# Seven block products for the latent queries of heads 4 to 15, and four reorderings, in a one-core diffusion step

## The chip, the core and the metric

One core of a Trainium2 chip runs the whole step as one program. The metric is the device time of that program in microseconds (us). The engines are TensorE (PE, with its weight loads shown apart as PEld), VectorE (DVE), ScalarE (ACT), GpSimd (POOL) and SyncE (SP), which issues most of the transfers.

## What is computed

One layer over 128 context tokens and 256 latent tokens of width 2048, in fp32. Cut to what matters:

```python
shift1, scale1, gate1, shift2, scale2, gate2 = split(silu(cond) @ w_ada + b_ada, 6)   # for c and for c_ctx
h = rms_norm(x) * (1 + scale1) + shift1
proj = h @ w_in            # q 16 heads x 128 | k, v 4 heads x 128 | hyena 3 x 1024 | two gates x 2048
q, k = rms_norm per head;  rotary positions on latent tokens
y_attn = softmax(q k^T / sqrt(128)) v @ w_attn_o     # latent: own keys + 128 cached; context: own keys
y_hy = (x0 * (long_conv(x1 * v, filter) )) @ w_hy_o
m = (sigmoid(gate_attn) * y_attn + sigmoid(gate_hyena) * y_hy) @ w_out
x = x + gate1 * rms_norm(m);  h = rms_norm(x) * (1 + scale2) + shift2
each of 16 experts takes its top tokens by router affinity: (silu(h w_gate) * (h w_up)) @ w_down, times affinity
x = x + gate2 * rms_norm(sum over experts)
```

## The kernel before

Activations stay on chip; every weight is read once. `hT` (in tile RB) holds h transposed: 16 groups of 128 channels by 384 tokens, the 128 context tokens first. Weights come through `ring`, four slots of 2 MB (or eight pieces of 1 MB for the experts), in an order written out by hand on SP: before each load, `slot_free` (L489) waits on the semaphore that says that the slot's last reader is done. There is no planner; each engine has its own instruction list, and semaphores tie the lists together.

By the trace the stages are: adaLN columns and Hyena filters to 135 us; the Hyena projections, already as seven block products of a 2 x 2 blocking (Strassen), to 320; keys, values and queries to 610; the heads to 913; the remaining gate and projection pairs to 1208; the output projection to 1380; router and selection to 1400; the 16 experts (25.2 MB of weights each) to 2335.

**Keys, values and queries.** Six blocks of 512 columns, in the order keys, values, then queries of heads 0 to 3, 4 to 7, 8 to 11 and 12 to 15 (i = 0 to 5). Each goes through `tokens` (L712): two loads of half the channels each, and for each half three groups of 8 matmuls, one per tile of 128 tokens. After each group `beside_qkv` (L939) slips in other PE work (transposes of keys, `queries(0)`, the adaLN sums of block 14). ACT copies finished groups out of PSUM (`evict`, L1682). On DVE stand meanwhile the adaLN steps of blocks 14 and 15 (`ada_steps_of`, L2247: two instructions of L2184 for one k, and a fold of L2227 and L2229 after the sixteenth), the Hyena output, `qk_norm` (L2394: squares, root on POOL by `head_roots`, rotation) for each group of four heads, and forms of hT and of the Hyena output (u_s1 to u_s4, h_s4).

**Heads.** For each head t PE runs `attend(t - 1)`, at t = 4, 8 and 12 `ada_sums(15 + t // 4)` (L688, which wait for DVE's fold), `scores(t)`, four or three products of a gate pair p = t // 2 (`gate_units`, L1051), `probabilities(t)`, `queries(t + 1)` and products of the projections (`proj_units`, L1079). Product 2 of a gate pair waits for `pair_weights(p)` (L2499) of DVE and for its forms of hT. DVE runs `maxima`, `normalise`, `third_gate`, `fourth_gate`, `proj_weights` (L2531), `fourth_proj`, `merge`, and adaLN steps in between: `STEPS` says how many in which head, (2, 4, 4, 6) and then 4 in each.

**After the heads.** `gate_pair` and `proj_pair` (L1139, L1168) take the rest; their second sums are DVE's L2599. The output projection runs four column blocks q: for each, `context_half` (L1232), then `broadcast_gates` (L1199) for q < 2, then `out_units(q, 0, 4)`, a second broadcast, and `out_units(q, 4, 7)`. DVE's `gate_rows` (L2784) reads each broadcast and makes the diagonals for the next.

**Experts.** A piece is 1 MB, 24 to an expert. `HOMES` lists where each piece of experts 0 to 2 goes: 17 homes, of which eight are the ring and nine lie in the tiles RC, RE and RB, whose tenants (accumulator `facc`, selection matrices, router weights) leave at different times. `first_expert` (L581) issues them with the waits for those tenants, `piece_free` waits for the release of a home by an earlier piece. Later experts use the ring alone.

Of the kernel before, what the change touches and what calls it, by code (L numbers as in the profile page):

```python
# [76 lines left out]
def build(nc, x_prompt, x_sample, cache_k, cache_v, cols, w_ada, w_in, qk_g, w_attn_o, f1_w, f_vec, f2_w,  # L77
# [3 lines left out]
    with ctx:  # L81
# [6 lines left out]
        def view(t, off, *dims):  # L88
# [21 lines left out]
        homes = [pieces[:, j, :] for j in range(8)] + [view(RC, j * 2 * FF, 2 * FF) for j in range(3)] + \  # L110
            [view(RE, j, 2 * FF) for j in (8192, 10240, 6144)] + [view(RB, j * 2 * FF, 2 * FF) for j in range(3)]
# [17 lines left out]
        selG, sel_cur = view(RB, 0, MT, NE // 2, P), view(RB, 3072, MT, P)  # L129
        ye = view(RB, 4096, 4, NC_)  # L130
# [8 lines left out]
        facc = view(RC, 0, MT, D)  # L139
# [17 lines left out]
        wr_amp = view(RE, 6144, 2, KT, 32)  # L157
        wr_shift = view(RE, 7168, 2, KT, NE)
        wr_sum, b_row = view(RE, 7680, 2 * NE), view(RE, 7712, 2, NE)
# [20 lines left out]
        o_s1, o_s2, o_s3, o_s4 = (view(RE, j * 1536, HK, TH) for j in range(4))  # L180
        g_w1, g_w2, g_w4 = (view(RA, j * 1024, HK, P) for j in range(3))
# [50 lines left out]
        MODS_AT = 384  # L232

# [53 lines left out]
        IN_HEADS = 3 * len(PAIRS)  # L287
# [39 lines left out]
        HEAD_SUMS = [("hyena", s_, c_) for s_ in PAIRS for c_ in (11, 22, 12)]  # L327
        for p_ in range(KT // 2):
# [20 lines left out]
        def by_unit(n):  # L349

            return N_GH <= n < N_GA and not from_ada(n) or N_WO <= n < N_WO + 6
# [22 lines left out]
        RING, SUMS, ROWS, SELS, OUTS = [0, 1, 2, 3, 4, 5, 6, 7], [8, 9, 10], [11, 12, 13], [14, 15], [16]  # L374
        HOMES = RING + SUMS + ROWS + SELS + OUTS + RING + SUMS + ROWS + SELS + RING + ROWS + RING + ROWS + RING + ROWS[:1] + RING
# [5 lines left out]
        def sem_of(home):  # L381

            return home if home < 8 else min(8 + (home - 8) // 2, 11)
# [29 lines left out]
        def _(sp):  # L413
# [135 lines left out]
            for c in range(4):  # L549
                for h in range(2):  # L550
                    half_block(N_WO + 2 * c + h, w_out, h, c)
# [23 lines left out]
            def load_piece(e, q, home):  # L575
                if q < 16:
                    sp.dma_start(homes[home], gate_piece(w_up if q % 2 else w_gate, e, q // 2)).then_inc(piece_in[sem_of(home)], 16)
                else:
                    sp.dma_start(homes[home], down_piece(e, q - 16)).then_inc(piece_in[sem_of(home)], 16)

            def first_expert():  # L581
                for q in range(PIECES):
                    if q < 8:
                        slot_free(N_EX + q // 2)
                    elif q == 11:
                        sp.wait_ge(wo_mul, 16)
                    elif q == 13:
                        sp.wait_ge(lg_sub, 1)
                    elif q == 14:
                        sp.wait_ge(lg_mm, MT)  # L590
                    elif q >= 17:
                        piece_free(*behind(0, q))
                    load_piece(0, q, home_of(0, q))

            def early_expert(e):
                for q in range(PIECES):
                    piece_free(*behind(e, q))
                    load_piece(e, q, home_of(e, q))
# [42 lines left out]

            first_expert()
# [14 lines left out]
        def _(pe):  # L657
# [281 lines left out]
            def beside_qkv(p):  # L939
# [45 lines left out]
                elif p < 20:  # L985
                    inverse(p - 12)
                elif p == 24:
# [4 lines left out]
                elif p == 25:  # L992
                    keys(1, 4)
                    ada_sums(14)
# [5 lines left out]
                elif p == 34:  # L1000
                    pe.wait_ge(at_kT, 4)
                    queries(0)

            for i in range(6):
# [46 lines left out]
            def gate_units(p, j0, j1):  # L1051

                n, w = gate_at(p), weights_of(p)
                for j in range(j0, j1):
# [7 lines left out]
                    elif j == 2:  # L1062
                        pe.wait_ge(forms, 2)
# [4 lines left out]
                    elif j == 4:  # L1068
                        pe.wait_ge(forms, 3)
# [38 lines left out]
            pe.wait_ge(qkv_raw, 18)  # L1108
            for t in range(KT):
                p = t // 2  # L1110
                if t > 0:
                    attend(t - 1)
                    if t % 4 == 0:
                        ada_sums(15 + t // 4, to=MODS_AT)
# [7 lines left out]
                else:  # L1122
                    gate_units(p, 4 if p else 5, 7)
                probabilities(t)
# [43 lines left out]
            def proj_pair(p):  # L1168
# [12 lines left out]
                pe.wait_ge(forms, 4)  # L1181
# [38 lines left out]
            def tile_logits(i):  # L1220
# [5 lines left out]
                for k in range(KT):  # L1226
                    g = k % 4
                    last = mm(bank(2, P, m * P, p0=32 * g, p1=32 * g + 32), wr_amp[:, min(m, 1), k, :],
                              hT[:, k, m * P:(m + 1) * P], start=k < 4, stop=k >= KT - 4)
# [18 lines left out]
            def out_units(q, j0, j1):  # L1248
# [11 lines left out]
                for j in range(j0, j1):  # L1260
# [12 lines left out]
                    elif j == 2:  # L1273
                        pe.wait_ge(forms, 5)
# [21 lines left out]
            for q in range(3):  # L1296
# [3 lines left out]
                context_half(q, 1)  # L1300
                if q < 2:
# [5 lines left out]
                out_units(q, 0, 4)  # L1307
# [77 lines left out]
            def expert(e, pair=None, turn=None, at=3, rest=None, gates=False):  # L1385
# [9 lines left out]
                def landing(q):  # L1395
                    pe.wait_ge(piece_in[sem_of(home_of(at, q))], (e - at) * 48 + 16 * loads_of(at, q))
# [81 lines left out]
            def last_two():  # L1478
# [3 lines left out]
                def landing(q):  # L1482
                    pe.wait_ge(piece_in[q % 8], (e - 3) * 48 + 16 * (loads_of(3, 0) + q // 8))
# [85 lines left out]
        def _(act):  # L1569
# [121 lines left out]

            def query_copy(h):
# [8 lines left out]
            for i in range(6):  # L1701
# [12 lines left out]
                if i == 3:  # L1714
                    act.wait_ge(yh_done, 8)
                    act.dma_start(kcN, cache_k).then_inc(cache_in, 16)
                    act.dma_start(vcN, cache_v).then_inc(cache_in, 16)
# [1453 lines left out]
```

## Time and profile before

| | us |
|---|---|
| median of three runs | 2357.31 |
| lowest and highest of them | 2355.85, 2359.18 |
| the profiled execution | 2359.29 |
| its span, first to last instruction | 2357.5 |
| PE busy in the span | 2209.2 (94%) |
| DVE busy | 1086.6 (46%) |
| ACT busy | 319.1 (14%) |
| POOL busy | 122.3 (5%) |
| bytes moved | 645.47 MB, mean 274 GB/s |

A row of the timeline is a run of like instructions on one engine: start, time, engine, line of the kernel, operation, tile written <- tiles read, shape, and the count after x; in brackets stands the idle time before it and what ended that. fp32 matmuls are recorded in two passes, so 8 matmuls show as x16. PEclk is the granted clock as a share of full speed.

### The profile page before, as it was taken

How to read it: one execution, taken by the hardware profiler on the slowest of the kernel's cores; microseconds unless marked ns; L12 is line 12 of the kernel's file. 1: busy time of each engine (PE TensorE's matmuls, PEld its weight loads, DVE VectorE, ACT ScalarE, POOL GpSimd, SP SyncE). 2: the span in 40 equal slices, each digit the busy share in tenths (PEclk: the TensorE clock that was granted, in tenths of full speed). 3: DMA queues.
4: the chain of work that ended last, by engine and by line, in shares of the span. 5: the costliest groups of instructions: out<-in, count | busy, mean ns of one | idle time of the engine just before them, and what ended most of it. 6: DMA issues, size and time to landing. Idle time of an engine off the chain costs nothing.

```text
span 2357.5 us, 26790 instructions
## 1 busy us (share of the span) xinstructions
PE 2209.2 (94%) x10616; PEld 1383.2 (59%) x10616; DVE 1086.6 (46%) x1770; ACT 319.1 (14%) x757; POOL 122.3 (5%) x130
## 2 busy tenths in 40 slices
PE   6999999999989999999999989999998888889886
PEld 3489964544779999999977753333332222222223
DVE  5188997647678778676663441110101010102114
ACT  3011110000223332001000021011110000000002
POOL 0011100000111121000000000100000000000000
PEclk9999999999999999999999999999999999999999
DMA  9965563443534354545452379999999999999997
GB/s 385 379 240 190 196 223 117 147 147 116 179 108 155 131 179 143 179 143 190 165 201 101 114 284 376 408 421 421 421 421 421 421 423 421 422 421 421 421 413 284
DMA packets 210292, 645.47 MB, mean 274 GB/s; under 512 B 10502, under 2 KB 80648, under 8 KB 161928
## 3 DMA queue, kind: packets, MB, share of 16 engines
q1 hardware_dynamic: 206248, 637.67, 70.0%
q10 hardware_dynamic: 3936, 6.27, 0.7%
q8 instruction: 78, 1.28, 0.2%
q14 instruction: 30, 0.25, 0.0%
HBM read 640.24 MB, written 3.67 MB: 273 GB/s over the span
## 4 chain that ended last, share of the span: by engine, by line
PE 74%; DMA 17%; DVE 4%; DVEq 2%; issue 1%; SPq 1%; ACT 1%; ACTq 0%; POOL 0%
PE PS L849 26%; DMA ring<-in_w_up 15%; PE PS L720 11%; PE PS L1457 9%; PE PS L1418 8%; PE PS L1256 4%; PE PS L1241 2%; PE PS L709 2%; PE PS L1382 1%; DMA ring<-in_w_down 1%; DMA ring<-in_w_ada 1%; PE PS L1495 1%; DVE RG L2986 1%; PE PS L1036 1%; PE PS L1360 1%
## 5 line engine op out<-in xcount | busy, mean ns | idle before, releaser
L1418 PE MATMUL PS<-ring,RF 128*48 128x512 f32 x1568 | 363.2, 597 | 62.1 <-DMA ring<-in_w_up 60.4
L2184 DVE SCALAR_TENSOR_TENSOR RG<-ring,SM,RG 128x512 f32<-128x512 f32 x450 | 330.6, 773 | 15.9 <-issue 0.6
L1418 PEld LDWEIGHTS PS<-ring,RF 128*48 128x48 f32 x1568 | 108.6, 123 | 300.0 <-issue 300.0
L720 PE MATMUL PS<-ring,RB 128*128 128x512 f32 x576 | 251.8, 593 | 0.0
L849 PE MATMUL PS<-RB,ring 128*128 128x192 f32 x1376 | 233.5, 327 | 0.2
L849 PEld LDWEIGHTS PS<-RB,ring 128*128 128x128 f32 x1376 | 226.1, 191 | 5.3 <-ACT RE L1661 0.8
L2981 DVE TENSOR_TENSOR RC<-RC,PS 128x512 f32<-128x512 f32 x84 | 56.4, 685 | 363.7 <-PE PS L1382 363.4
L1457 PE MATMUL PS<-ring,RF 128*48 128x512 f32 x864 | 194.7, 609 | 2.9 <-DVE RF L2990 2.9
L720 PEld LDWEIGHTS PS<-ring,RB 128*128 128x128 f32 x576 | 108.3, 190 | 127.6 <-issue 127.2
L2986 DVE TENSOR_TENSOR RG<-RF,PS 48x512 f32<-48x512 f32 x32 | 22.1, 690 | 307.3 <-ACT RF L1903 272.8
L1457 PEld LDWEIGHTS PS<-ring,RF 128*48 128x48 f32 x864 | 58.9, 126 | 133.6 <-issue 132.4
L849 PE MATMUL PS<-RE,ring 128*128 128x192 f32 x768 | 130.1, 326 | 0.0
L849 PEld LDWEIGHTS PS<-RE,ring 128*128 128x128 f32 x768 | 124.9, 190 | 0.1
L1382 PE MATMUL PS<-RB,RF 112*128 112x512 f32 x168 | 84.2, 624 | 0.0
L849 PE MATMUL PS<-XX,RF 128*128 128x192 f32 x480 | 82.1, 326 | 0.0
L849 PEld LDWEIGHTS PS<-XX,RF 128*128 128x128 f32 x480 | 78.7, 190 | 0.0
L1903 ACT ACTIVATE RF<-PS 48x512 f32<-48x512 f32 x28 | 16.5, 590 | 444.3 <-PE PS L1418 412.7
L1495 PE MATMUL PS<-ring,RF 128*48 128x512 f32 x256 | 57.6, 595 | 9.8 <-DMA ring<-in_w_up 9.8
L1914 ACT ACTIVATE RB<-PS 48x512 f32<-48x512 f32 x56 | 33.1, 591 | 221.5 <-PE PS L1457 220.8
L1382 PEld LDWEIGHTS PS<-RB,RF 112*128 112x128 f32 x168 | 28.6, 190 | 49.3 <-issue 43.2
L1241 PE MATMUL PS<-ring,RC 128*128 128x512 f32 x128 | 56.0, 593 | 0.0
L2050 POOL COPY RF<-RE 128x768 f32<-128x768 f32 (+1 forms) x15 | 12.4, 827 | 809.9 <-PE PS L1418 688.2
(414 smaller groups left out, 2639.9 us busy)
## 6 DMA issues: line engine op xcount, KB each, us to landing
ring<-in_w_down SPq DMA_DIRECT2D x124, 1024.0 KB, 14.2
ring<-in_w_gate SPq DMA_DIRECT2D x118, 1024.0 KB, 13.0
ring<-in_w_up SPq DMA_DIRECT2D x118, 1024.0 KB, 14.5
ring<-in_w_ada SPq DMA_DIRECT2D x48, 2048.0 KB, 9.1
ring<-in_w_in SPq DMA_DIRECT2D x38, 2048.0 KB, 8.9
ring<-in_w_attn_o SPq DMA_DIRECT2D x8, 2048.0 KB, 8.5
ring<-in_w_out SPq DMA_DIRECT2D x8, 2048.0 KB, 8.6
ring<-in_w_hy_o SPq DMA_DIRECT2D x4, 2048.0 KB, 9.8
```

What stands on the lines that cost most here:

```text
L709: last = mm(bank(c, T), w[:, c * P:(c + 1) * P], hT[:, k, :], start=k == 0, stop=k == KT - 1)
L720: last = mm(bank(b0 + m), lhs[:, h * HK + k, m * P:(m + 1) * P], ring[:, (n + h) % 4, k, :], start=(h == 0 and k == 0), stop=(h == 1 and k ...
L849: last = mm(bank(b, TH), w(k), x(k), start=start and k == 0, stop=k == kn - 1, skip_group_check=not start)
L1241: last = mm(bank(2 + q % 2), mixT[:, h * HK + k, 0:P], ring[:, n % 4, k, :], start=h == 0 and k == 0, stop=h == 1 and k == HK - 1)
L1256: last = mm(bank(b, 2 * P), x(k), w(k), start=start and k == 0, stop=k == HK - 1, skip_group_check=not start)
L1382: mm(bank(4 + n % 3), s_cur[0:64 + SLOTS, m * P:(m + 1) * P], ye[0:64 + SLOTS, 2 * i + u, :], start=True, stop=True).then_inc(e_sc, 1)
L1418: last = mm(bank(n, p0=64 * u, p1=64 * u + SLOTS), xeT[:, 0, kk, :] if first else x_cur[:, kk, :], homes[home_of(at, 2 * i + u)][:, k * FF ...
L1457: last = mm(bank(2 + i, p0=64 * u, p1=64 * u + SLOTS), hTe[:, k, :], homes[home_of(at, 16 + k)][:, (2 * i + u) * NC_:(2 * i + u + 1) * NC_ ...
L1495: last = mm(bank(n, p0=64 * u, p1=64 * u + SLOTS), x_cur[:, kk, :], pieces[:, (q + u) % 8, k * FF + n * NC_:k * FF + (n + 1) * NC_], start ...
L2184: last = stt(out=acc[c], in0=w, scalar=cond[:, kk, c:c + 1], in1=acc[c], op0=ALU.mult, op1=ALU.add)
L2981: tt(facc[:, m, q], facc[:, m, q], bank(4 + n % 3), ALU.add).then_inc(e_acc, 1)
L2986: tt(h_s[0:SLOTS, n, :], act_s[0:SLOTS, :], bank(n, p0=64, p1=64 + SLOTS), ALU.mult).then_inc(e_h, 1)
```

## The change

It has five parts.

1. Blocks i = 3, 4 and 5 (heads 4 to 15): the context tile stays a plain product (`qkv_context`), and the 256 latent tokens go by seven products of 8 matmuls of 128x256 (`qkv_units`). ACT copies each product out (`context_rows`, `latent_rows`), POOL adds three parts for each block (`add_rows`), DVE makes sums of the weights (`qkv_weights`, `third_qkv`, `fourth_qkv`, four sums of 128x2048 for each block) and four forms of hT (q_s1 to q_s4). The ring slots of these blocks are free after product 4 (first half) and product 6 (second half). `ada_sums(14)` comes two places earlier.
2. Head stage: `ada_sums` of t = 4, 8, 12 go behind the gate products of t = 5, 9, 13; `STEPS` and DVE's `read_block` follow, and `proj_weights` of these heads moves to the next one.
3. Output projection: the first two products of q = 0 come ahead of the first broadcast, and `add_out(0, 11)` ahead of `gate_rows`.
4. Expert prefetch: an eighteenth home (in XX) and another order; `facc` changes place with the selection matrices, the router's weights and its transposed rows move, and one piece is loaded among the loads of w_out.
5. The counts and semaphores that follow from these.

```diff
+        homes = [pieces[:, j, :] for j in range(8)] + [view(RB, j * 2 * FF, 2 * FF) for j in (0, 2, 1)] + \
+            [view(RE, j, 2 * FF) for j in (10240, 8192, 6144)] + [view(RC, j * 2 * FF, 2 * FF) for j in range(3)] + \
+            [view(XX, 0, 2 * FF)]
...
+            if n < N_GH:
+                return unit_at("qkv", (n - N_QKV) // 4, 6 if n % 4 else 4)
...
+            for c in range(4):
+                for h in range(2):
+                    half_block(N_WO + 2 * c + h, w_out, h, c)
+                if c == 1:
+                    sp.wait_ge(blocks_used, by_pe(N_WO - 2))
+                    load_piece(0, 0, home_of(0, 0))
...
+            def qkv_context(i, h):
...
+                for k in range(HK):
+                    last = mm(bank(0), hT[:, h * HK + k, 0:P], ring[:, n % 4, k, :],
+                              start=h == 0 and k == 0, stop=h == 1 and k == HK - 1)
...
+                    if j == 0:
+                        last = part(b, lambda k: hT[:, k, P:2 * P], lambda k: wa[:, k, lo], True)
...
+                    elif j == 2:
+                        pe.wait_ge(forms, 2)
+                        pe.wait_ge(unit_weights, w + 1)
+                        last = part(b, lambda k: q_s2[:, k, :], lambda k: q_t2[:, k, :], False)
...
+                    elif j == 4:
+                        pe.wait_ge(forms, 3)
+                        pe.wait_ge(unit_weights, w + 2)
+                        last = part(b, lambda k: q_s3[:, k, :], lambda k: wa[:, k, hi], False)
...
+                    else:
+                        pe.wait_ge(unit_weights, w + 3)
+                        last = part(b, lambda k: hT[:, HK + k, 2 * P:T], lambda k: wb[:, k, lo], False)
...
+            for i in SEVEN:
+                qkv_context(i, 0)
+                beside_qkv(6 * i)
+                qkv_context(i, 1)
+                beside_qkv(6 * i + 1)
+                for r, (j0, j1) in enumerate(((0, 2), (2, 4), (4, 6), (6, 7))):
+                    qkv_units(i, j0, j1)
+                    beside_qkv(6 * i + 2 + r)
...
-                    if t % 4 == 0:
-                        ada_sums(15 + t // 4, to=MODS_AT)
...
+                    if t > 4 and t % 4 == 1:
+                        ada_sums(15 + t // 4, to=MODS_AT)
...
+                if q == 0:
+                    out_units(0, 0, 2)
...
-                out_units(q, 0, 4)
+                out_units(q, 0 if q else 2, 4)
...
+            for i in SEVEN:
+                for c in (11, 22, 12):
+                    add_rows(i, c)
+                if i < 5:
+                    head_roots(i - 1)
...
+                tt(q_t1, wa[:, :, 2 * P:NC_], wa[:, :, 0:2 * P], ALU.subtract)
+                dve.drain()
+                tt(q_t2, wb[:, :, 2 * P:NC_], q_t1, ALU.subtract).then_inc(unit_weights, 1)
...
+                dve.wait_ge(unit, unit_at("qkv", i, 1))
+                dve.drain()
+                tt(wb[:, :, 0:2 * P], wb[:, :, 0:2 * P], q_t2, ALU.subtract).then_inc(unit_weights, 1)
...
+            qkv_weights(5)
+            third_qkv(5)
+            fourth_qkv(5)
             ada_steps_of(15, HK, KT)
-            qk_norm(3, 12)
+            dve.wait_ge(unit, unit_at("qkv", 5, 3))
+            tt(h_s4, hT[:, HK:KT, 0:TH], h_s2, ALU.subtract).then_inc(forms, 1)
+            qk_norm(3, 4)
...
-            STEPS = (2, 4, 4, 6) + (4,) * 12
+            STEPS = (2, 4, 4, 3, 3) + (4,) * 8 + (5, 5, 6)
...
-                if t > 0 and t % 4 == 0:
-                    read_block(15 + t // 4)
...
+                    if t > 4 and t % 4 == 1:
+                        proj_weights(p)
...
+                if q == 0:
+                    add_out(q, 11)
                 gate_rows(0, g_rows, 6, diag_ready, g_bc, g_used, 4 * q, 4 * q + 2)
```

## Rows read from the trace of the kernel before

**Rows 1.** The page's part 4: shares of the chain that ended last.

```profile
PE 74%; DMA 17%; DVE 4%; DVEq 2%; issue 1%; SPq 1%; ACT 1%; ACTq 0%; POOL 0%
```

**Rows 2.** Windows: us, busy PE, PEld, DVE, ACT, POOL, PEclk, DMA share, GB/s.

```profile
320.00:605.00 285.00, 285.00 (x776) 138.43 (x775) 197.53 (x322) 16.60 (x29) 9.10 (x4) 1.00 0.43 151
...
930.00:1208.00 278.00, 278.00 (x1719) 278.00 (x1719) 188.86 (x264) 25.72 (x75) 0.00 (x0) 1.00 0.50 167
...
1400.00:1500.00 100.00, 96.78 (x459) 40.20 (x457) 14.29 (x33) 12.15 (x24) 12.22 (x7) 0.98 0.96 375
1500.00:2300.00 800.00, 716.64 (x3043) 239.61 (x3041) 95.98 (x178) 65.88 (x119) 13.71 (x20) 0.99 1.01 421
```

**Rows 3.** Chain of waits: start, us, engine, tile, line, instructions.

```profile
561.74 41.20 PE PS L720 x96
...
1311.14 48.43 PE PS L1256 x224
```

**Rows 4.** Timeline of SyncE, query blocks: start, us from first issue to last.

```profile
477.03 27.49 SPq L507 DMA_DIRECT2D ring<-in_w_in  x2
```

**Rows 5.** DMA issues between 500 and 520 us: KB, us to landing.

```profile
ring<-in_w_in SPq DMA_DIRECT2D x1, 2048.0 KB, 7.8
ring<-in_w_ada SPq DMA_DIRECT2D x1, 2048.0 KB, 12.7
```

**Rows 6.** Timeline of VectorE, query blocks and output projection.

```profile
572.27 11.82 DVE L2184 SCALAR_TENSOR_TENSOR RG<-ring,SM,RG 128x512 f32<-128x512 f32 x16
585.73 0.69 DVE L2362 TENSOR_TENSOR RF<-RE 128x512 f32<-128x512 f32 x1
602.24 1.29 DVE L2512 TENSOR_TENSOR RC<-ring,RC 128x512 f32<-128x512 f32 x2
...
1256.82 2.28 DVE L2730 TENSOR_TENSOR RB<-ring 128x2048 f32<-128x2048 f32 x1
```

**Rows 7.** Timeline of PE at the first head.

```profile
618.09 0.99 PE L692 MATMUL PS<-SM,RG 128*128 128x2 f32 x8
618.95 5.45 PE L849 MATMUL PS<-XX,RC 128*128 128x192 f32 x32
...
629.44 0.81 PE L1016 MATMUL PS<-RA 128*128 128x384 f32 x2
```

**Rows 8.** Timelines of VectorE and GpSimd at 306 to 309 us.

```profile
306.43 0.80 POOL L2009 TENSOR_TENSOR RE<-RE 128x192 f32<-128x192 f32 x1 [7.16 <-ACT RE L1661]
306.69 1.08 DVE L2184 SCALAR_TENSOR_TENSOR RF<-ring,SM,RF 128x512 f32<-128x512 f32 x1
308.52 0.74 DVE L2184 SCALAR_TENSOR_TENSOR RF<-ring,SM,RF 128x512 f32<-128x512 f32 x1
```

**Rows 9.** Timeline of PE at the start of head 4.

```profile
688.98 1.87 PE L692 MATMUL PS<-SM,RG 128*128 128x2 f32 x8 [5.53 <-DVE RG L2229]
...
693.83 6.10 PE L849 MATMUL PS<-RB,ring 128*128 128x192 f32 x32
```

**Rows 10.** Timelines of VectorE and PE after the last head.

```profile
907.38 0.69 DVE L2229 TENSOR_TENSOR RG<-RG 64x512 f32<-64x512 f32 x1
929.31 0.35 DVE L2599 TENSOR_TENSOR RE<-RE,PS 128x192 f32<-128x192 f32 x1
929.82 2.84 PE L849 MATMUL PS<-RB,RA 128*128 128x192 f32 x16 [0.45 <-DVE RE L2599]
```

**Rows 11.** Timeline of PE in the output projection, first block.

```profile
1226.37 2.42 PE L1205 MATMUL PS<-RF,RG 128*128 128x512 f32 x4 [3.24 <-DVE RF L2780]
1228.58 8.37 PE L1256 MATMUL PS<-ring,RC 128*128 128x256 f32 x32
1236.79 7.07 PE L1256 MATMUL PS<-RB,XX 128*128 128x256 f32 x32
1243.69 1.88 PE L1205 MATMUL PS<-RF,RG 128*128 128x512 f32 x4
```

**Rows 12.** Timeline of SyncE, first expert: first issue after a release.

```profile
1404.51 17.79 SPq L579 DMA_DIRECT2D ring<-in_w_down  x7
```

More of the change, by code:

```diff
@@ L232, in build @@
         MODS_AT = 384
+        Q_B = (1, 2)
+        SEVEN = range(3, 6)
         def bank(b, n=512, off=0, p0=0, p1=P):
@@ L327, in build @@
         HEAD_SUMS = [("hyena", s_, c_) for s_ in PAIRS for c_ in (11, 22, 12)]
+        HEAD_UNITS += [("qkv", i_, j) for i_ in SEVEN for j in range(7)]
+        HEAD_SUMS += [("qkv", i_, c_) for i_ in SEVEN for c_ in (11, 22, 12)]
         for p_ in range(KT // 2):
@@ L349, in by_unit @@
         def by_unit(n):
-            return N_GH <= n < N_GA and not from_ada(n) or N_WO <= n < N_WO + 6
+            return qkv_at(3) <= n < N_GA and not from_ada(n) or N_WO <= n < N_WO + 6
         def last_unit(n):
@@ L597, in early_expert @@
                     piece_free(*behind(e, q))
+                    if e == 1 and home_of(e, q) == 15:
+                        sp.wait_ge(piece_sem(16), before_pieces(16) + 32)
                     load_piece(e, q, home_of(e, q))
@@ L1001, in beside_qkv @@
                     pe.wait_ge(at_kT, 4)
+                    pe.wait_ge(unit_weights, IN_HEADS)
                     queries(0)
-            for i in range(6):
+            def qkv_context(i, h):
+                n = qkv_at(i) + h
+                block_in(n)
+                if h == 0:
+                    pe.wait_ge(qkv_raw, 7 if i == 3 else 6 + i)
+                for k in range(HK):
+                    last = mm(bank(0), hT[:, h * HK + k, 0:P], ring[:, n % 4, k, :],
+                              start=h == 0 and k == 0, stop=h == 1 and k == HK - 1)
+                if h:
+                    last.then_inc(qkv_tile, 1)
@@ L1005, in _ @@
+            for i in range(3):
                 tokens(qkv_at(i), 0, hT, unit_read if i == 0 else qkv_raw,
@@ L1700, in _ @@
             act.wait_ge(u_ready, 2)
-            for i in range(6):
+            for i in range(3):
                 if i == 0:
@@ L2014, in _, with add_rows @@
                 add_units("hyena", s, 12)
-            for i in range(4):
-                head_roots(i)
+            def add_rows(i, c):
+                at = {11: 1, 22: 4, 12: 5}[c]
+                pool.wait_ge(unit_read, unit_at("qkv", i, at))
+                d = qN[i - 2][:, slice(0, 2) if c == 11 else slice(2, 4), 2 if c == 22 else 1, :]
+                g_.tensor_tensor(d, d, spare_q[{11: 0, 22: 1, 12: 2}[c]], ALU.add).then_inc(unit_added, 1)
+            head_roots(0)
+            head_roots(1)
+            for i in SEVEN:
+                for c in (11, 22, 12):
+                    add_rows(i, c)
+                if i < 5:
+                    head_roots(i - 1)
             for p in range(KT // 2):
@@ L2392, in qk_ready, with qk_norm @@
                 dve.drain()
-            def qk_norm(i, raw):
-                qk_squares(i, raw)
+            def qk_norm(i, block):
+                qk_squares(i, block)
                 for m in range(MT):
@@ L2427, in _ @@
             hyena_out(5)
-            ada_steps_of(14, 13, KT)
-            hyena_out(6)
-            hyena_out(7)
-            qk_norm(1, 6)
-            ada_steps_of(15, 0, HK)
-            qk_norm(2, 9)
+            hyena_out(6)
+            qkv_weights(3)
+            hyena_out(7)
+            tt(q_s1, hT[:, 0:HK, 2 * P:T], hT[:, HK:KT, 2 * P:T], ALU.add)
+            dve.drain()
+            tt(q_s2, q_s1, hT[:, 0:HK, P:2 * P], ALU.subtract).then_inc(forms, 1)
+            tt(q_s3, hT[:, 0:HK, P:2 * P], hT[:, 0:HK, 2 * P:T], ALU.subtract)
+            dve.drain()
+            tt(q_s4, hT[:, HK:KT, P:2 * P], q_s2, ALU.subtract).then_inc(forms, 1)
+            third_qkv(3)
+            fourth_qkv(3)
+            ada_steps_of(14, 13, KT)
+            qk_norm(1, 2)
+            qkv_weights(4)
+            third_qkv(4)
+            ada_steps_of(15, 0, 2)
+            fourth_qkv(4)
+            ada_steps_of(15, 2, HK)
+            qk_norm(2, 3)
             tt(u_s1, hyT[:, 0:HYH, TH:T], hyT[:, HYH:HYT, TH:T], ALU.add)
```

209 lines of the change are left out of this document (149 added, 60 removed).

## The prediction

> **What bounds the kernel now.** I read the chain of waits first: three quarters of the span hang on TensorE (PE), a sixth on DMA, and only 4% on VectorE (DVE) [rows 1]. Then the busy time by stage [rows 2], which splits that average into two regimes. From 320 to 605 us and from 930 to 1208 us PE is busy for the whole stretch at the full granted clock, so work taken from PE there shows and work added to another engine doesn't, until that engine is late. From 1500 us on PE is busy 717 of 800 us while the DMA engines stand at 1.01 of their time and 421 GB/s: there the expert weights set the pace, and whatever is won earlier arrives at the end only by letting their stream start earlier. Between the two, 1400 to 1500 us, the stream runs at 375 GB/s. I keep each part of the change to its own stage and then add.
>
> **Seven products for heads 4 to 15.** A plain 512-column block costs 96 matmul records in 41.20 us, 0.429 us each; the seven-product stage that already exists costs 224 records of half the columns in 48.43 us, 0.216 us each [rows 3]. A changed block has 32 records of the first kind (context rows) and 7 x 16 = 112 of the second: 13.7 + 24.2 = 38.0 us. That is 3.2 us less, 9.8 us over three blocks, all of it in the stretch where PE never waits.
>
> Part is handed back by the ring. The loads of this stage are already issued only as PE frees a slot: two issues of SyncE stretch over 27.49 us [rows 4]. Now the first half of a block is free only after its fifth product, and the second after its seventh. Between the fifth product and the next block PE has two products, 2 x 3.46 = 6.9 us, while a load lands 7.8 us after its issue [rows 5]: a wait of about 1.2 us with the issue itself. The second half of block 4 shares the DMA engines with an adaLN load that took 12.7 us [rows 5]; I put it at 11 us after its issue against 8 us of PE work in front of it, 2.7 us. For block 5, without that neighbour, 1.0 us. Together about 5 of the 9.8 us; bounds 2 (the loads cross sooner) and 8 (each second half takes 12.7). So the last query block ends some 5 us earlier, at about 604.5 instead of 610.
>
> DVE pays. Each block has four sums over 128x2048 at 2.28 us, 9.1 us, and the forms of hT add four of half that size, 4.7 us: 32 us in all [rows 6]. DVE is busy 197.5 of these 285 us [rows 2], so there is room for the total; its order is what matters. The last sum of block 5 waits for that block's second product, five products before the end: 604.5 - 5 x 3.46 = 587.2; with its own 2.3, 589.5. Behind it on DVE stand the second half of adaLN block 15 (16 steps in 11.82 us and a fold of 1.5: 13.3), h_s4 (1536 columns, 1.7), then qk_norm(3) and pair_weights(0), which ran from 585.73 to 603.5, 17.8 us [rows 6]. That ends at 589.5 + 13.3 + 1.7 + 17.8 = 622.3 us, 19 us later than before. PE needs these weights for the third product of the first gate pair, which began at 618.95 [rows 7] and would now be wanted at 613.5. It waits 8.8 us instead, and starts 3.3 us later than before; the softmax of head 0 stands behind the same DVE work, and the two products after the wait, 5.45 us in the row, would take twice that at half the clock, 5.4 us more. I take half of that: the second head's scores, at 629.44 [rows 7], go to about 635.5, **6 us behind** instead of 5 ahead. Bounds: 5 ahead, if DVE's order holds its pace, to 3.3 + 5.4 = 8.7 behind.
>
> GpSimd's nine additions (128x256) have nobody waiting but the squares of the next norm. Beside one GpSimd addition of 0.80 us a DVE step took 1.08 us instead of 0.74 [rows 8]: 9 x 0.34 = 3 us of DVE, mostly in its slack; I take 0.3 us, bounds 0 and 3. The Trainium skill, "SBUF — State Buffer", section "Who interferes with whom", says that a VectorE instruction with two SBUF inputs and a GpSimd instruction that reads SBUF lock each other out for the whole instruction; by it the nine would cost up to 9 x 0.8 = 7 us of DVE. The trace agrees that there is a cost, and shows 0.34 us [rows 8]. ScalarE's added copies run beside PE, which waits for them only two products later.
>
> **Moving the adaLN sums in the head stage.** At the start of head 4 PE waits 5.53 us for the fold of adaLN block 16 and then runs slow: 8 small products 1.87 us, where they took 0.99 when nothing was waited for [rows 7], and 32 gate records 6.10 instead of 5.45 us [rows 7, 9]. That is 0.9 + 0.65; the scores between them, at the same pace as the small products, I estimate at 1.8 more: 3.4 us for the clock, 8.9 us in all. In the new order the sums stand behind the gate products of head 5 and DVE has three steps fewer before head 4 (3 x 1.48 = 4.4 us), and the fold after them. PE reaches the scores of head 4 with the 6 us lag but without that wait: 6 - 8.9 = -2.9. At head 5 the fold and the proj_weights moved there (2.1 us of DVE; their load is issued a head later and lands about when it is needed) take back 0.5, an estimate: **-2.4 us** from the start to here. Bounds: +2 if the lag persists in full beyond the wait, -7 if DVE had no lag.
>
> The steps taken away at head 3 come back: heads 13, 14 and 15 get one, one and two more, 4 x 1.48 = 5.9 us of DVE, and proj_weights(6), 2.1 us, moves into head 13. DVE is dense there: its fold at 907.38 and everything behind it up to 929.31 follow with hardly a wait, and PE is already 0.45 us late behind the sum of 929.31 [rows 10]. So what DVE is late reaches PE at that sum, less its waits in heads 14 and 15, about 1.1 us: **+4.8 us**; bounds 0 and 5.9. From there to 1208 us PE has no idle time to absorb it [rows 2].
>
> **Out stage.** PE waits 3.24 us for the second broadcast of gates at 1226.37, and then runs 32 products in 8.37 us that later take 7.07, and 4 broadcasts in 2.42 that later take 1.88 [rows 11]. Two units of 3.5 us pulled ahead of the first broadcast, and add_out(0,11) ahead of gate_rows, shorten the wait to about 1.5 us and keep the clock up: 3.24 - 1.5 = 1.7, 8.37 - 7.07 = 1.3 and 2.42 - 1.88 = 0.5 [rows 11], **-3.5 us**; bounds -5 and 0 (the gate rows are then late by the time that add_out takes).
>
> **Expert prefetch.** One more home is 1.05 MB, at 421 GB/s [rows 2] 2.5 us. But the first pieces come free only at 1404.51, when SyncE's wait for a release ends [rows 12]; following its queue in the old and the new order of homes, both have issued the same number of pieces at about 1510 us. I take **0**; bounds +2.5 (a home released later holds the queue up) and -7 (half of what 46 GB/s below full rate over 100 us are worth, 11 us, and the home).
>
> **Sum.** -2.4 + 4.8 - 3.5 + 0.3 + 0 = -0.8 us. The profiled execution took 2359.29 us (2357.5 of span and 1.8 around it); it would take 2358.5. It lies 2.0 above the median of the runs, so for the median, 2357.31 - 0.8 = **2356.5 us**.
>
> **The rivals.**
> (a) DVE keeps its pace at the first head: the loads and its own waits let qk_norm(3) and pair_weights(0) finish in time, so that the 5 us of QKV survive. For it: DVE is idle for 87 us of this stretch [rows 2] and gets 32 more; against it: the chain behind block 5 is serial. It gives 5 at head 0 and 8.9 less 0.5 at head 4: 2357.3 - 5 - 8.4 + 4.8 - 3.5 + 0.3 = 2345.5.
> (b) The prefetch pays: the 1400 to 1500 stretch goes at nearly full rate because of the new order of homes, 7 us, the bound above: 2349.5. For it: 375 against 421 GB/s [rows 2]; against it: these holes are waits for releases, which an eighteenth home only moves by one piece.
> (c) Slower: the lag of the first head isn't repaid at head 4. It decides if DVE reaches head 4 more than 5 us late (it gets 4.4 us of steps back on the way), because then DVE, and not PE, still sets the pace there, and PE meets the wait of 5.53 us in another place: behind the sums and the proj_weights moved into head 5. For it: the norm of heads 12 to 15 is also spread over heads 1 to 4; against it: the three steps fewer. The term is then +6 instead of -2.4: 2356.5 + 8.4 = 2364.9.
> (d) The change doing nothing to PE isn't a real case: the record counts are fixed by the code.
>
> **How the numbers follow.** Forecast 0.48, rival a 0.17, b 0.15, c 0.20. 0.2%, about what a measurement of this kernel can tell from no change, is 4.7 us: 2352.6 to 2362.0. The forecast's own spread, from its bounds, is about 5 us on each side; I give 0.05 of it to faster and 0.02 to slower, and of a and b 0.29 to faster and 0.03 to same: faster 0.34, same 0.44, slower 0.22. The range takes in a and c at their prices, 2345 to 2365.
>
> **What would show each step.** PE's query blocks at 38 us with waits for w_in of 1 to 3 us between them; the third gate product waiting on VectorE from 613.5 to 622 us; no wait at the start of head 4 and gate products there at 5.4 us; a wait of PE for VectorE near 929 us grown from 0.45 to some 5; the wait of 3.24 us in the out stage halved; a first 100 us of experts near 375 GB/s. I am wrong if the second head's scores start before 629 us, if the last heads lose nothing, or if the stream of 1400 to 1500 us exceeds 400 GB/s.

## The result, and the profile after

| | before | after |
|---|---|---|
| median of ten runs, us | 2357.47 | 2362.30 |
| lowest and highest | 2355.55, 2360.42 | 2361.50, 2363.42 |
| profiled execution, its span | 2359.29, 2357.5 | 2362.21, 2360.4 |

The change makes the kernel slower by 4.8 us: ratio 1.0019, 95% interval 1.0010 to 1.0027. The forecast was 2356.5, no change to speak of; the time lies in the range, near the price of the rival that ends slower, but the mechanism is the forecast's own with one term, the lag at the first head, too small. Between the two profiled executions the difference is 2.9 us, because that of before lies 1.8 above the median of its runs and that of after on it; the traces are read against 2.9, and what makes the other 1.9 no trace shows.

The chain of waits of after has lost PE's share to DVE and DMA [rows 1]:

```profile
PE 71%; DMA 18%; DVE 5%; DVEq 2%; issue 1%; ACT 1%; SPq 1%; ACTq 0%; POOL 0%
```

By stage (columns as in [rows 2]), PE now idles for 4 us of the query stretch, while DVE has 18 us more to do there:

```profile
320.00:605.00 285.00, 281.10 (x923) 166.93 (x923) 215.74 (x310) 21.87 (x45) 12.75 (x9) 0.99 0.42 149
...
1400.00:1500.00 100.00, 96.78 (x460) 41.43 (x461) 15.52 (x37) 12.89 (x26) 12.22 (x7) 0.98 0.88 348
1500.00:2300.00 800.00, 714.66 (x3039) 239.31 (x3037) 95.25 (x177) 65.31 (x119) 13.71 (x20) 0.99 1.01 419
```

PE's timeline of after, from the second changed block to the last heads and the output projection, is the counterpart of [rows 7, 9, 10, 11]:

```profile
533.33 8.83 PE L1053 MATMUL PS<-ring,RB 128*128 128x512 f32 x16 [3.27 <-DMA ring<-in_w_in]
...
549.78 7.07 PE L1066 MATMUL PS<-RA,RC 128*128 128x256 f32 x32
556.68 7.07 PE L1066 MATMUL PS<-ring,RC 128*128 128x256 f32 x32
...
567.98 7.13 PE L1053 MATMUL PS<-ring,RB 128*128 128x512 f32 x16 [0.33 <-DMA ring<-in_w_in]
575.34 7.13 PE L1053 MATMUL PS<-ring,RB 128*128 128x512 f32 x16 [0.22 <-DMA ring<-in_w_in]
...
603.36 3.62 PE L1066 MATMUL PS<-ring,RB 128*128 128x256 f32 x16
...
626.18 7.03 PE L889 MATMUL PS<-XX,RC 128*128 128x192 f32 x32 [10.29 <-DVE RC L2705]
...
638.61 0.81 PE L1119 MATMUL PS<-RA 128*128 128x384 f32 x2
...
694.27 5.36 PE L889 MATMUL PS<-RB,ring 128*128 128x192 f32 x32
...
712.53 0.81 PE L1119 MATMUL PS<-RA 128*128 128x384 f32 x2
...
915.22 1.54 PE L889 MATMUL PS<-RE,ring 128*128 128x192 f32 x8 [1.73 <-DVE ring L2742]
...
935.35 2.84 PE L889 MATMUL PS<-RB,RA 128*128 128x192 f32 x16 [1.48 <-DVE RE L2792]
...
1228.50 7.07 PE L1360 MATMUL PS<-ring,RC 128*128 128x256 f32 x32
1236.87 1.98 PE L1309 MATMUL PS<-RF,RG 128*128 128x512 f32 x4 [1.30 <-DVE RF L2976]
1238.69 7.07 PE L1360 MATMUL PS<-RB,XX 128*128 128x256 f32 x32
1245.60 1.88 PE L1309 MATMUL PS<-RF,RG 128*128 128x512 f32 x4
```

The row to look at is that of 626.18: the wait of 10.29 us for the first gate pair's weights. What stands in front of it is in the chain of waits of after (start, us, engine, tile, line), from the second product of the last block to those weights:

```profile
584.85 4.55 PE PS L1066 x21
589.48 2.29 DVE ring L2598
591.77 0.66 DVEq L2328
...
604.37 0.69 DVE RG L2369
605.05 1.79 DVEq L2510
606.94 0.69 DVE RF L2512
...
611.90 2.28 POOL SM L2118
614.27 1.13 DVE RE L2522
615.48 1.06 DVE RE L2525
616.62 1.05 DVE RE L2522
...
624.74 0.69 DVE RC L2705
```

That is the serial chain which the prediction laid out: fourth sum, adaLN steps and fold, h_s4, the norm of heads 8 to 11, pair_weights(0).

How far after is behind before at four places, from the starts of the scores of a head and of two later rows:

| place | before | after | behind |
|---|---|---|---|
| scores of head 1 | 629.44 | 638.61 | 9.2 |
| scores of head 5 | 711.99 | 712.53 | 0.5 |
| the product behind the second sum after the heads | 929.82 | 935.35 | 5.5 |
| second broadcast of the output projection | 1243.69 | 1245.60 | 1.9 |
| span | 2357.5 | 2360.4 | 2.9 |

```profile
711.99 0.81 PE L1016 MATMUL PS<-RA 128*128 128x384 f32 x2
```

That is the row of before at head 5. The query blocks of before end with this one, 3.2 us behind those of after (603.36 + 3.62):

```profile
603.11 7.03 PE L720 MATMUL PS<-ring,RB 128*128 128x512 f32 x16
```

### The profile page after: what moved, and what is told of

Read it like the earlier page. It is cut to its first block, busy times and chain, and to the rows that moved or that the text cites. A ratio compares the mean times of both kernels' runs of the same rounds, so it can differ in the third digit from the quotient of the medians.

```text
span 2360.4 us, 27158 instructions
## 1 busy us (share of the span) xinstructions
PE 2196.6 (93%) x10760; PEld 1408.9 (60%) x10760; DVE 1123.6 (48%) x1786; ACT 323.9 (14%) x772; POOL 124.2 (5%) x139
## 4 chain that ended last, share of the span: by engine, by line
PE 71%; DMA 18%; DVE 5%; DVEq 2%; issue 1%; ACT 1%; SPq 1%; ACTq 0%; POOL 0%
PE PS L889 25%; DMA ring<-in_w_up 15%; PE PS L1564 9%; PE PS L1525 8%; PE PS L760 5%; PE PS L1360 4%; PE PS L1066 2%; PE PS L1345 2%; PE PS L749 2%; PE PS L1488 1%; PE PS L1053 1%; DMA ring<-in_w_ada 1%; DVE RG L2324 1%; DVEq L2328 1%; PE PS L1637 1%
## 5 line engine op out<-in xcount | busy, mean ns | idle before, releaser
L1525 PE MATMUL PS<-ring,RF 128*48 128x512 f32 x1568 | 358.7, 595 | 64.6 <-DMA ring<-in_w_up 62.9
L3180 DVE TENSOR_TENSOR RB<-RB,PS 128x512 f32<-128x512 f32 x84 | 56.4, 685 | 361.8 <-PE PS L1488 361.5
L1564 PE MATMUL PS<-ring,RF 128*48 128x512 f32 x832 | 186.5, 607 | 2.4 <-DVE RF L3189 2.4
L760 PE MATMUL PS<-ring,RB 128*128 128x512 f32 x288 | 126.8, 593 | 0.0
L760 PEld LDWEIGHTS PS<-ring,RB 128*128 128x128 f32 x288 | 54.0, 190 | 62.4 <-issue 62.2
L1488 PE MATMUL PS<-RC,RF 112*128 112x512 f32 x168 | 83.2, 618 | 0.0
L1602 PE MATMUL PS<-ring,RF 128*48 128x512 f32 x256 | 57.6, 595 | 9.3 <-DMA ring<-in_w_up 9.3
L2042 ACT ACTIVATE RC<-PS 48x512 f32<-48x512 f32 x56 | 33.1, 591 | 219.8 <-PE PS L1564 219.1
L1488 PEld LDWEIGHTS PS<-RC,RF 112*128 112x128 f32 x168 | 28.4, 189 | 49.3 <-issue 43.2
```

The lines of the kernel that those rows point to most:

```text
L760: last = mm(bank(b0 + m), lhs[:, h * HK + k, m * P:(m + 1) * P], ring[:, (n + h) % 4, k, :], start=(h == 0 and k == 0), stop=(h == 1 and k ...
L1488: mm(bank(4 + n % 3), s_cur[0:64 + SLOTS, m * P:(m + 1) * P], ye[0:64 + SLOTS, 2 * i + u, :], start=True, stop=True).then_inc(e_sc, 1)
L1525: last = mm(bank(n, p0=64 * u, p1=64 * u + SLOTS), xeT[:, 0, kk, :] if first else x_cur[:, kk, :], homes[home_of(at, 2 * i + u)][:, k * FF ...
L1564: last = mm(bank(2 + i, p0=64 * u, p1=64 * u + SLOTS), hTe[:, k, :], homes[home_of(at, 16 + k)][:, (2 * i + u) * NC_:(2 * i + u + 1) * NC_ ...
L1602: last = mm(bank(n, p0=64 * u, p1=64 * u + SLOTS), x_cur[:, kk, :], pieces[:, (q + u) % 8, k * FF + n * NC_:k * FF + (n + 1) * NC_], start ...
L3180: tt(facc[:, m, q], facc[:, m, q], bank(4 + n % 3), ALU.add).then_inc(e_acc, 1)
```

## The experiments

Theory 1: VectorE's chain in front of the first head turns the products' gain into a lag of 9 us, which nothing later takes back. Theory 2: the products pay, and a reordering costs the time. The first four kernels take the parts one by one, beside a median of 2358.36 for before.

**seven_alone** is before with the new block products and their sums, `SEVEN = range(3, 6)`, and none of the three reorderings.

> The kernel before with the seven block products of heads 4 to 15 alone (no reordering of the heads, of the output projection or of the prefetch). Theory 1 (VectorE's chain at the first head eats the gain): scores of head 1 start near 638.6 us, 9.2 us later than the 629.44 of before, and as the wait for the fold at head 4 is VectorE's too, it stays; 2357.5 + 9 = 2366.5 us, 2364 to 2368. Theory 2 (the products give their 4 to 5 us, and the loss comes from the reorderings): 2352 to 2355 us.

2368.39 us, ratio 1.0048 (1.0034 to 1.0062), 0.4 above the range that was expected. The scores of head 1 start at 638.86, and the wait at head 4, which the other parts would have removed, has come along with DVE [rows 9]:

```profile
699.06 1.86 PE L702 MATMUL PS<-SM,RG 128*128 128x2 f32 x8 [5.88 <-DVE RG L2336]
```

So by themselves the products cost 10 us by the medians, and 8.0 between the two spans (2365.5 and 2357.5). Theory 2 falls.

**heads_alone** is before with the second part alone.

```diff
-                    if t % 4 == 0:
-                        ada_sums(15 + t // 4, to=MODS_AT)
...
+                    if t > 4 and t % 4 == 1:
+                        ada_sums(15 + t // 4, to=MODS_AT)
...
-            STEPS = (2, 4, 4, 6) + (4,) * 12
+            STEPS = (2, 4, 4, 3, 3) + (4,) * 8 + (5, 5, 6)
```

> The kernel before with the head stage's reordering alone (adaLN sums one head later, the new counts of steps, proj_weights moved). Theory 1: the head-4 loss of 8.9 us goes, so scores of head 5 start about 8 us before the 711.99 of before; the last heads give back 5: 2357.5 - 8.4 + 5 = 2354 us, 2352.5 to 2356. Theory 2 (the reordering is the loss): 2358 to 2363 us.

2353.78 us, ratio 0.9982 (0.9973 to 0.9991). The scores of head 5 start at 702.47, 9.5 us before those of before, and PE's waits in the last heads are those of after (1.73, 0.32, 1.49 us).

**without_seven** is after with the plain blocks: the second, third and fourth parts.

> The changed kernel with the plain query blocks: all three reorderings, no seven products. Theory 1: as heads_alone, less 3.6 for the output projection, with at most 1 lost in the prefetch: 2351 us, 2349 to 2353, that is some 11 us under the changed kernel. Theory 2: 2362 us or more, since the products' gain is taken away.

2350.02 us, ratio 0.9967 (0.9956 to 0.9979): under both kernels, and 12.3 us under after.

```profile
702.60 0.81 PE L1046 MATMUL PS<-RA 128*128 128x384 f32 x2
```

Its head 5 stands 9.9 us before that of after: the whole lag of the first head is still there. It stays so to the end, where the spans are 2350.5 and 2360.4; where the medians get their other 2.4 us from no trace shows.

**prefetch_alone** is before with the eighteenth home, the new order and the moved tiles.

> The kernel before with the expert prefetch alone (eighteenth home, new order, moved tiles). Theory 1 (worth nothing): 2357.5 us, 2356 to 2359. Theory 2 (the new order holds the queue of loads up): 2360 to 2362 us. If the home pays: 2353 to 2355 us.

2358.44 us, ratio 1.0003 (0.9994 to 1.0012): nothing, either way.

The next four look for the cause inside the two terms, beside a median of 2357.30 for before.

**norm_in_heads** takes the norm out of the chain. VectorE's total work is the same.

```diff
-            qk_norm(3, 4)
...
                 if t == 1:
-                    qk_squares(4, 5)
+                    qk_squares(3, 4)
                 elif 2 <= t < 5:
-                    qk_rotate(4, t - 2)
+                    qk_rotate(3, t - 2)
...
+                if t == 6:
+                    qk_squares(4, 5)
+                elif t == 7:
+                    qk_rotate(4, 0)
+                    qk_rotate(4, 1)
+                elif t == 8:
+                    qk_rotate(4, 2)
+                    qk_ready()
```

> The changed kernel with 16 us of VectorE work taken from in front of the first head: the norm of heads 8 to 11 goes to heads 1 to 4, where that of heads 12 to 15 was, and that one to heads 6 to 8 (the gate weights' sums stay in their first place until head 9, so that the norm's tiles are free). Theory 1 (VectorE's chain behind the last block's fourth sum makes the lag): weights of the first gate pair ready near 610 us, no wait of TensorE there, scores of head 1 near 626 instead of 638.6 us, scores of head 5 near 699 instead of 712.5; heads 6 to 8 then carry 15 us more of VectorE and lose some 5: 2362.3 - 13 + 5 = 2354 us, 2350 to 2357. Theory 2 (loads and ScalarE's copies make the lag): scores of head 1 still near 638 us and 2362 us or more.

2356.11 us, ratio to before 0.9995 (0.9986 to 1.0004). The wait at the third gate product is gone, and PE is 4.7 us ahead of the kernel before at head 1 [rows 7] and 4.7 us ahead of without_seven at head 5. About 1.6 us of either figure was there before the first changed instruction, since the first stage of this execution was that much shorter (last section); the block products' part is 3.1 to 3.2 us:

```profile
624.72 0.81 PE L1119 MATMUL PS<-RA 128*128 128x384 f32 x2
...
697.85 0.81 PE L1119 MATMUL PS<-RA 128*128 128x384 f32 x2
...
735.44 0.46 PE L1137 MATMUL PS<-RA,RE 128*128 128x128 f32 x2 [2.51 <-issue]
```

From head 6 on, where 15 us of VectorE had to go, PE waits 2.51, 0.38 and 2.60 us in three heads, and 698 against 702.6 becomes 849.72 against 846.58 at head 13. The rows of these waits name no engine; the first ends just behind VectorE's copy of head 6's probabilities, which stands behind four adaLN instructions (731.26, 3.44 us):

```profile
734.78 0.56 DVE L2865 COPY RA<-PS 128x384 f32<-128x384 f32 x1
```

6 us of the 12 come back; the rest is, as far as these rows show, VectorE's work itself, which found no free place in those heads either.

**pair_first** exchanges two neighbours on VectorE.

```diff
-            qk_norm(3, 4)
...
             pair_weights(0)
+            qk_norm(3, 4)
             for t in range(KT):
```

> The changed kernel with one exchange on VectorE: the weight sums of the first gate pair before the norm of heads 8 to 11 instead of behind it. Theory 1: TensorE's wait of 10.29 us at the third gate product goes (ready near 610 us), but the maxima of head 0 still come at 626 us, so the wait moves to the probabilities of head 0: scores of head 1 near 635 instead of 638.6 us, 2358.5 us, 2357 to 2361. If the weights alone were the cause: scores of head 1 near 628 us and 2352 us.

2364.47 us, 2.2 above after (3.5 between the spans): the expectation missed. The third product starts at 615.48, but the fourth waits longer than the third did:

```profile
632.12 5.33 PE L889 MATMUL PS<-XX,RC 128*128 128x192 f32 x16 [13.79 <-ACT RE L1768]
```

It needs a PSUM bank that ScalarE copies out, and that copy is queued on ScalarE behind the exponentials of head 0, which wait for the maxima, which wait for the norm (628.49 there). I had followed VectorE's and PE's queues, and not ScalarE's. Also VectorE, now earlier at pair_weights(0), waits 2.37 us for that block to land.

**adds_first** lets GpSimd's additions of the last block run before the root that they followed.

```diff
-            for i in SEVEN:
+            for i in (3, 4):
...
-                if i < 5:
+                if i < 4:
                     head_roots(i - 1)
+            for c in (11, 22, 12):
+                add_rows(5, c)
+            head_roots(3)
```

> The changed kernel with GpSimd's three additions of the last block ahead of the roots of the norm of heads 8 to 11, so that they run while VectorE does adaLN steps and not beside the rotation. Theory 1 (the lock of the two engines costs path here): the three instructions of the rotation that took 1.13, 1.06 and 1.05 us take 0.69, the wait of TensorE at the third gate product is about 1.2 us shorter (9.1), 2361.1 us. If the slow instructions have another cause they stay: 2362.3 us.

2362.23 us against 2362.30: nothing. The rotation's instructions take 0.69 us as expected, but the 16 adaLN instructions, now beside the additions, take 13.27 instead of 11.82 us [rows 6], and PE's wait is 11.12:

```profile
592.22 13.27 DVE L2327 SCALAR_TENSOR_TENSOR RG<-ring,SM,RG 128x512 f32<-128x512 f32 x16
...
616.26 0.69 DVE L2525 TENSOR_TENSOR RE<-RE,SM 128x512 f32<-128x512 f32 x1 [2.45 <-POOL SM L2118]
```

1.17 us won and 1.45 lost: the price follows the additions.

**last_heads** reorders the end of the heads in without_seven, with the same work.

```diff
+                        ada_beside_heads(at, at + 2)
+                        fourth_proj(p)
+                        three_weights(N_GA, g_w1, g_w2)
+                        ada_beside_heads(at + 2, STEP_AT[t + 1])
...
                 three_weights(n + 1, p_w1, p_w2)
+                if p == 0:
+                    add_22(sig_a, g_unit, p, A0[0], g_copied, g_added)
                 fourth_weights(n + 1, p_w2, p_w4)
...
-            ada_sums(19, to=MODS_AT)
```

> without_seven with VectorE's order changed at the end of the heads, same work: the last product's weights of the last projection pair and the three sums for the first gate pair come before the last four adaLN steps, the second sum of that pair comes before the fourth weight sum, and TensorE takes the sums of adaLN block 19 after the fourth product of that pair. Theory 1 (the 5 us lost between heads 13 and 930 us are VectorE's order): TensorE's waits of 1.73, 0.32 and 1.49 us go, 2350 - 3.5 = 2346.5 us, 2345.5 to 2348. If they only move to another product: 2350 us.

2350.68 against 2350.02: nothing. The three waits become 0.41 us on ScalarE and 2.34 us for the fourth weight sum, with a granted clock of 0.66 from 915 to 920 us behind it, so that 16 records take 4.55 us instead of 2.84:

```profile
915.52 4.55 PE L879 MATMUL PS<-XX,RA 128*128 128x192 f32 x16 [2.34 <-DVE RA L2627]
```


The last four test what follows from this, beside a median of 2357.82 for before.

**two_blocks** gives the last block (heads 12 to 15) back to the plain product.

```diff
-        SEVEN = range(3, 6)
+        SEVEN = range(3, 5)
...
+            tokens(qkv_at(5), 0, hT, unit_read, lambda m: unit_at("qkv", 4, (0, 6, 5)[m]),
+                   qkv_tile, lambda h, m: beside_qkv(30 + 3 * h + m))
...
-            qkv_weights(5)
-            third_qkv(5)
-            fourth_qkv(5)
```

> The changed kernel with the seven products for heads 4 to 11 only; the last block (heads 12 to 15) goes by the plain product. VectorE then has 9.1 us less in front of the first head, and nothing that waits for the last block's second product. Theory 1 (the chain behind that wait makes the lag): the first gate pair's weights are ready at about 615 us, TensorE needs them at 618 and doesn't wait; scores of head 1 at about 628.5, 1 us before the 629.44 of before, and 2349 us, 2347.5 to 2351. If each block of seven products costs its share: two thirds of the 12 us that all three cost above without_seven, 2358 us.

2350.47 us, ratio to before 0.9970 (0.9958 to 0.9982), as without_seven. VectorE has the first weights ready in time, and PE takes them without a wait:

```profile
611.20 1.29 DVE L2704 TENSOR_TENSOR RC<-ring,RC 128x512 f32<-128x512 f32 x2
...
616.83 5.45 PE L889 MATMUL PS<-XX,RC 128*128 128x192 f32 x32
...
627.33 0.81 PE L1121 MATMUL PS<-RA 128*128 128x384 f32 x2
```

The scores of head 5 start at 700.94, 1.7 us before those of without_seven, and as much was there from the first stage (last section). So two of the three blocks cost nothing, and give next to nothing; the whole price is paid when the third, the last in order, is added. What that block costs alone no run shows.

**steps_left_out** leaves four adaLN steps of block 19 out of the sum.

```diff
                 for k in range(k0, k1):
+                    if k in (51, 54, 59, 60):
+                        continue
```

> without_seven with four of the sixteen adaLN steps of block 19 left out of the sum, one in head 13, one in head 14, two in head 15 (so that each of these heads has four steps, and the modulation of that block is not the reference's). Theory 1 (the 5 us lost in the last heads are these 5.9 us of VectorE): TensorE's waits of 1.73, 0.32 and 1.49 us go, 2350 - 4.5 = 2345.5 us, 2344.5 to 2347. If the move of proj_weights to head 13 is the cause: 2349 to 2350 us.

2346.57 against 2350.02 by the medians: 3.5 us of the 5 in the last heads are these steps. One wait is left:

```profile
919.84 2.84 PE L879 MATMUL PS<-RB,RA 128*128 128x192 f32 x16 [1.09 <-DVE RE L2634]
```

It was 0.45 in before [rows 10]; the sums of proj_weights, moved from head 12 to head 13, are the likely rest, which no run took apart.

**head4_and_out** keeps the heads of before, but for the place of the sums at head 4, and has the output projection's reordering.

```diff
-                    if t % 4 == 0:
+                    if t > 4 and t % 4 == 0:
                         ada_sums(15 + t // 4, to=MODS_AT)
...
                     gate_units(p, 0, 4)
+                    if t == 4:
+                        ada_sums(16, to=MODS_AT)
```

> The kernel before with two edits alone: at head 4 the sums of adaLN block 16 come after the gate products instead of before the scores (heads 8 and 12, the steps and proj_weights stay as before), and the output projection's reordering. Theory 1: at head 4 TensorE waits 1 to 3 us for the gate weights and the softmax instead of 5.53 and the lower clock, so 5 us less there, and nothing is lost in the last heads; with 3.6 for the output projection 2357.5 - 8.6 = 2349 us, 2347.5 to 2351. If VectorE, late at head 4 by its six steps, sets the pace anyway: 2353 us.

2353.26 us, ratio 0.9979 (0.9969 to 0.9988), the second of the two expected times. Nothing is lost in the last heads (a wait of 0.44 us there), but VectorE's six steps at head 3 are late for something else:

```profile
691.05 2.84 PE L849 MATMUL PS<-XX,RC 128*128 128x192 f32 x16 [2.45 <-DVE RC L2516]
694.43 2.87 PE L849 MATMUL PS<-XX,RC 128*128 128x192 f32 x16 [0.55 <-ACT RE L1665]
...
713.68 4.55 PE L849 MATMUL PS<-RB,ring 128*128 128x192 f32 x16 [2.26 <-ACT RE L1665]
```

**head4_out_two** is the same with the block products of heads 4 to 11.

> head4_and_out with the seven products for heads 4 to 11. Theory 1: 1 us less than head4_and_out, 2348 us, 2346.5 to 2350. If VectorE's added sums of two blocks are late too: 2352 us or more.

2350.94 us, ratio 0.9972 (0.9960 to 0.9984); 2.3 under head4_and_out in the medians, 1.9 in the spans. Of that only 0.3 us is there at the second broadcast of the output projection (1236.15 against 1236.46), so the two blocks again give next to nothing. I expected 2348, 2350 at most: missed. The best kernels of the study, without_seven, two_blocks, last_heads and head4_out_two, lie between 2350.0 and 2350.9 and can't be told apart.

## Why the prediction was wrong, step by step

**The products on PE: right in price, too large in gain.** Two products follow one another in 6.90 us (549.78 to 556.68), the 2 x 3.46 of the sum. But the last query block ends 3.2 us earlier than before, at 606.98 instead of 610.14, where the prediction had some 5 and went on with 604.5, which is 5.6. norm_in_heads shows the same gain at the other end, 3.1 to 3.2 us at heads 1 and 5 with the first stage's part taken off.

**The loads: nearly right.** 1.2, 2.7 and 1.0 us were forecast, 4.9 together; after has 3.27 us at 533.33, 0.33 at 567.98 and 0.22 at 575.34. Not forecast was the slower pace after the longest of them, at a granted clock of 0.81 from 533 to 542 us: 8.83 us for a context half which takes 7.13 in the next block, 1.7 more. Sum 5.5.

**The chain in front of the first head: right in mechanism, too small in size. This step failed.** The forecast let pair_weights(0) end at 622.3 and the scores of head 1 be 6 us behind, at most 8.7; they ended at 626.0 and the lag was 9.2. Of the 6, 3.3 were the later start of the third gate product and 2.7 its slow pace; measured were 7.2 (626.18 against 618.95) and 1.9. By the rows of the chain: the fourth sum began at 589.48 and not 587.2, 2.3 us, because the query blocks had gained 3.2 us and not the 5.6 that this figure stands on; and three instructions of the rotation took 1.13, 1.06 and 1.05 us instead of 0.69 each, 1.2 us, beside GpSimd's additions, for which I had allowed 0.3. That this chain sets head 1 held: seven_alone shows the same lag without any other part, norm_in_heads takes it away by emptying the chain, two_blocks by not starting it.

**Head 4: right.** The lag falls from 9.5 at head 3 (674.88 against 665.39) to 0.5 at head 5, 9.0 us for a forecast of 8.9, less 0.5. With 9.2 instead of 6 in front, +0.5 came out where -2.4 was forecast. No second thing happened here, and rival c, a wait of PE that moves to head 5, didn't occur.

**The last heads: right**, +5.0 (0.5 to 5.5) for +4.8. steps_left_out puts 3.5 of it on the four steps; another order of the same work gained nothing (last_heads).

**Output projection: right**, 5.5 to 1.9, -3.6 for -3.5; the wait is 1.30 for 1.5, and the 32 products take 7.07.

**Prefetch: right**: prefetch_alone is before again. In after the stretch of 1400 to 1500 us moves 348 GB/s and not 375 (373 in without_seven, with the same prefetch), but more was loaded ahead of it (169 against 137 GB/s from 1208 to 1380 us); the two profiles put the rest of the span at +1.0 (1.9 to 2.9), where 0 was forecast.

So the profiles add up, +0.5 + 5.0 - 3.6 + 1.0 = 2.9, and the forecast's sum, -2.4 + 4.8 - 3.5 + 0.3 = -0.8, lies 3.7 under it: 2.9 in the first term, 0.7 behind the output projection. A sum near zero made of terms of 4 to 9 us gets its sign from such a miss of 3 us. What I never worked out was the other sum, the change without its main part: by the forecast's own terms -8.4 at head 5 instead of -2.4 (without_seven measured -9.4, after +0.5), which says that the products were to be left out.

Rival a didn't occur in after. norm_in_heads makes its condition, VectorE in time at head 1: the gain survives, but only until VectorE meets its work again, at heads 6 to 8. Rival b, a prefetch that pays, got nothing.

## What to carry to other kernels

A block product saves time on one engine and charges another: price the added sums where the dearest chain of that other engine runs, one block at a time, since two blocks were free here and adding the third cost 10 to 12 us. When several parts change at once, work out the sum without each part too; the reorderings alone were worth 8 us, and the headline part took more than that back. Moving work of the late engine within its dense stretch only moved the wait (pair_first, last_heads, adds_first); taking 15 us of it out, into later heads, won half of the price back (norm_in_heads). And before two traces are compared at a late instruction, compare them at an early one that the change doesn't touch.

## What the runs showed of the hardware that I had not expected

GpSimd's additions cost VectorE about the same wherever they stand: three of them slowed three instructions of the rotation by 0.44, 0.37 and 0.36 us, or, 20 us earlier, sixteen adaLN instructions by 1.45 us together. And GpSimd pays as well: in adds_first the same addition of 128x256 took 2.48 us when it began inside VectorE's fourth sum, and 0.72 later on:

```profile
590.01 2.29 DVE L2601 TENSOR_TENSOR ring<-ring,RA 128x2048 f32<-128x2048 f32 x1 [1.60 <-PE PS L1066]
590.41 2.48 POOL L2148 TENSOR_TENSOR RE<-RE 128x256 f32<-128x256 f32 x1 [18.91 <-ACT RE L1810]
600.77 0.72 POOL L2148 TENSOR_TENSOR RE<-RE 128x256 f32<-128x256 f32 x1 [7.88 <-ACT RE L1810]
```

The additions of after, by the timeline of GpSimd:

```profile
614.14 1.85 POOL L2148 TENSOR_TENSOR RE<-RE 128x256 f32<-128x256 f32 x2
615.96 1.17 POOL L2148 TENSOR_TENSOR RE<-RE,RF 128x256 f32<-128x256 f32 x1
```

The Trainium skill, "SBUF — State Buffer", section "Who interferes with whom", has the ports that the two engines share as an exclusive lock, under which the later one waits out the whole instruction of the other. The trace agrees, within 0.15 us: the addition of 590.41 ends 0.59 us behind VectorE's sum, a little less than the 0.72 that one takes, and when VectorE's three slow instructions in after began (614.27, 615.48, 616.62), GpSimd's additions, which end at 614.86, 615.99 and 617.13, still had 0.59, 0.51 and 0.51 us to run, of which VectorE lost 0.44, 0.37 and 0.36.

The first stage took one of two lengths, also between kernels whose instructions there are the same. From 46 to 51 us, long before the altered query blocks (from 479 us), the granted clock is 0.66 to 0.69 in eight of the fourteen profiled executions and 1.00 in the other six, and the Hyena products start at 134.95 to 135.45 us in the eight and at 133.25 to 133.49 in the six. The rows of before and of norm_in_heads, in the columns of [rows 2]:

```profile
46.00:51.00 5.00, 5.00 (x12) 1.80 (x14) 2.16 (x3) 1.19 (x2) 0.00 (x0) 0.66 1.03 408
46.00:51.00 5.00, 5.00 (x24) 1.66 (x23) 2.87 (x4) 1.20 (x2) 0.00 (x0) 1.00 1.03 410
```

The six are prefetch_alone, norm_in_heads, two_blocks, steps_left_out, head4_and_out and head4_out_two; start times in their traces are about 1.6 us early beside those of the others. without_seven and steps_left_out, for one, have the same instructions up to head 13, and the scores of head 0 start at 611.44 and at 609.79. Before and after both belong to the eight (134.95 and 135.11), so this is not in the 2.9 us between them. Whether it is in the 4.8 us between their medians is open, since only one execution of each has a trace.
